# Prefix loads through one queue in order of use, seven token buffers, and one S5 block to a w_ada tile

**Profile.** How to read it: one execution, slowest core, us unless ns; L and a number is a source line. 1 busy time by engine, 2 the same in 40 slices (tenths; PEclk the granted TensorE clock), 3 DMA queues, 4 the chain that set the end, 5 groups by cost and what they waited for, 6 DMA issues and landing times.

```text
span 2038.4 us, 24529 instructions; the slowest of 8 cores (2016.7 to 2038.4 us)
## 1 busy us (share of the span) xinstructions
PE 1794.1 (88%) x8880; PEld 857.2 (42%) x8880; DVE 678.8 (33%) x1296; ACT 407.7 (20%) x725; POOL 307.4 (15%) x444
## 2 busy tenths in 40 slices
PE   2265798899799998898988999999999999999996
PEld 1132454354343443344554444444443444444442
DVE  1564438507641414132354101113300001332038
ACT  3422525425512210211035000000000000000012
POOL 0336016405530112131000000000000000000000
PEclk8676899899899998998998999999999999999998
DMA  9986574445589757746126644334047443321543
GB/s 216 184 151 166 147 142 89 81 82 97 96 183 168 146 99 130 134 93 192 47 52 102 116 83 76 70 63 93 1 79 139 83 81 67 65 47 26 98 102 147
DMA packets 44534, 215.55 MB, mean 106 GB/s; under 512 B 21488, under 2 KB 21744, under 8 KB 27264
## 3 DMA queue, kind: packets, MB, share of 16 engines
q0 software_dynamic: 14432, 159.46, 45.1%
q1 hardware_dynamic: 29984, 54.52, 7.9%
HBM read 360.56 MB, written 12.85 MB: 183 GB/s over the span
## 4 chain that ended last, share of the span: by engine, by line
PE 70%; DMA 14%; DVE 6%; issue 4%; POOL 3%; ACT 2%; SPq 1%; DVEq 0%; POOLq 0%; ACTq 0%
PE bank L1079 29%; PE bank L1094 14%; PE bank L919 5%; PE bank L1022 5%; PE bank L788 5%; PE bank L911 4%; DMA ring<-w_ada 3%; DMA T<-ks 2%; DMA ring<-w_qk 2%; DMA ring<-w_vg 2%; PE bank L722 2%; DMA wgu<-w_gu 2%; PE bank L982 1%; DVE r_s L1574 1%; DMA xs<-xm 1%
## 5 line engine op out<-in xcount | busy, mean ns | idle before, releaser
L1079 PE MATMUL bank<-h2T,wgu 128*128 128x512 bf16 x2816 | 613.1, 381 | 4.4 <-DMA wgu<-w_gu 4.4
L1079 PEld LDWEIGHTS bank<-h2T,wgu 128*128 128x128 bf16 x2816 | 276.2, 98 | 340.6 <-issue 11.2
L1094 PE MATMUL bank<-wd,act 128*128 128x512 bf16 x1152 | 249.0, 379 | 0.0
L1758 DVE TENSOR_TENSOR act<-bank,sgb 128x512 bf16<-128x512 f32 x88 | 60.9, 692 | 552.4 <-PE bank L1079 552.4
L1352 ACT ACTIVATE sgb<-bank 128x512 bf16<-128x512 f32 x88 | 52.5, 597 | 803.8 <-PE bank L1079 803.8
L1094 PEld LDWEIGHTS bank<-wd,act 128*128 128x128 bf16 x1152 | 112.6, 98 | 136.1
L679 POOL DMA_DIRECT2D wgu<-w_gu x44 | 23.2, 528 | 747.8 <-PE bank L1079 676.7
L1765 DVE TENSOR_TENSOR dt<-bank,g2bc 128x512 f32<-128x512 f32 x96 | 66.4, 691 | 175.8 <-PE bank L1094 173.6
L796 PE MATMUL bank<-ring,hp 128*128 128x512 bf16 x512 | 121.1, 392 | 0.0
L911 PE MATMUL bank<-hm,ring 128*128 128x512 bf16 x512 | 115.5, 387 | 4.1 <-DMA ring<-w_qk 4.1
L919 PE MATMUL bank<-ring,hm 128*128 128x512 bf16 x512 | 112.1, 379 | 2.0 <-DMA ring<-w_vg 2.0
(11 more groups left out here) (208 smaller groups left out, 1808.5 us busy)
## 6 DMA issues: line engine op xcount, KB each, us to landing
ring<-w_ada POOLq DMA_DIRECT2D x24, 2048.0 KB, 18.5
wgu<-w_gu POOLq DMA_DIRECT2D x44, 1024.0 KB, 9.6
wd<-w_dn POOLq DMA_DIRECT2D x8, 2304.0 KB, 17.1
xs<-xp SPq DMA_DIRECT2D x8, 1024.0 KB, 18.9
ring<-w_kv POOLq DMA_DIRECT2D x4, 2048.0 KB, 26.0
ring<-w_qk POOLq DMA_DIRECT2D x4, 2048.0 KB, 23.6
ring<-w_vg POOLq DMA_DIRECT2D x4, 2048.0 KB, 29.9
ring<-w_out POOLq DMA_DIRECT2D x4, 2048.0 KB, 18.2
```

The source lines that it names most:

```text
L1079: ins = e.matmul(t.b[i % 8][:], t.wgu[f % 3][:, j, kc, :], t.h2T[kc][:, g * 512:(g + 1) * 512], start=(kc == 0), stop=(kc == 15))
L1094: ins = e.matmul(t.b[i % 8][:], t.act[fi][:, tt * 128:(tt + 1) * 128], w[:, fi, :], start=(fi == 0), stop=(fi == n - 1))
L1758: e.tensor_tensor(t.act[q // 2][:, (q % 2) * 512:(q % 2) * 512 + 512], t.b[ffn_index(part, 2 * q + 1) % 8][:], t.sgb[k % 2][:], op=ALU.mul ...
```

**Old kernel.**

| quantity | value |
|---|---|
| median of 3 runs (range) | 2034.14 us (2033.28 to 2037.14) |
| profiled execution | 2039.49 us |
| its span, slowest core (all cores) | 2038.4 us (2016.7 to 2038.4) |
| PE busy | 1794.1 us, 88% |
| DVE / ACT / POOL busy | 33% / 20% / 15% |
| queue of GpSimd (q0), queue of SyncE (q1) | 159.46 MB, 54.52 MB |

**Reference program.**

```python
mod = (cond @ w_ada[layer] + b_ada[layer])[:, None, :]
sh1, sc1, g1, sh2, sc2, g2 = jnp.split(mod, 6, axis=-1)
h = rms_norm(x, norm1_w[layer]) * (1.0 + sc1) + sh1
proj = h @ w_in[layer]
q, k, v, g, u = jnp.split(proj, [D_RET, 2 * D_RET, 3 * D_RET, 4 * D_RET], axis=-1)
...
ret = head_group_norm(retention(q, k, v), ret_norm_w[layer])
ssm = s5_scan(u, s5_a_re[layer], s5_a_im[layer], s5_log_step[layer], s5_b_re[layer],
              s5_b_im[layer], s5_c_re[layer], s5_c_im[layer], s5_d[layer])
...
x = x + g1 * mix
h = rms_norm(x, norm2_w[layer]) * (1.0 + sc2) + sh2
gate, up = jnp.split(h @ w_gate_up[layer], 2, axis=-1)
x = x + g2 * ((jax.nn.silu(gate) * up) @ w_down[layer])
return rms_norm(x, final_norm_w)
```

**Modification.** The prefix tiles move from the queue of SyncE to that of GpSimd and stand there between the `w_ada` tiles, two ahead of each of the first four; they have seven buffers, four of them in the room of `hm`, which is written only later. SyncE issues the S5 parameters first. Loads of `w_ada` tiles 3 and 4 are issued ahead of the C powers; tiles 5 to 7 and `w_u` come between C powers in another order. TensorE builds S5 blocks 0 to 6 after `w_ada` tiles 2 to 7 (blocks 2 and 3 after tile 4) and block 7 after the second `w_u` tile; before, blocks 0 to 4 stood ahead of tiles 5 to 7, block 5 after tile 7, and blocks 6 and 7 among the `w_u` tiles. VectorE and ScalarE follow the same order. The tiles of `xm` stay on the queue of SyncE and now start once the last of these `w_ada` tiles has landed, instead of once `w_u` has.

```diff
--- before.py
+++ after.py
@@ -129,8 +129,10 @@
     t.w1o = [m(f"w1o{i}", [128, 1024], BF16) for i in range(2)]; t.ko = [m(f"ko{i}", [16, 8, 128], BF16) for i in range(2)]
     t.Dd = m("Dd", [16, 1024], BF16)
     t.xs.append(m("xs2", [128, D]))
+    m = Map(nc, zone + 32768)
+    t.xs += [m(f"xs{i}", [128, D]) for i in range(3, 7)]
     m = Map(nc, ring + 16384 * (SLOT["A", 8] % 3))
-    t.xm = [m(f"xm{i}", [128, D]) for i in range(2)] + t.xs[2:]
+    t.xm = [m(f"xm{i}", [128, D]) for i in range(2)] + t.xs[2:3]
     m = Map(nc, vb)
     t.vb = [m(f"vb{i}", [128, 4, 8, 16]) for i in range(2)]
 
@@ -248,7 +250,7 @@
     def slots(name, k):
         return [nc.alloc_semaphore(f"{name}{i}") for i in range(k)]
 
-    s.d_ring = slots("d_ring", 3); s.d_xs = slots("d_xs", 3); s.d_st = slots("d_st", 2); s.d_mat = slots("d_mat", 2)
+    s.d_ring = slots("d_ring", 3); s.d_xs = slots("d_xs", 7); s.d_xm = slots("d_xm", 3); s.d_st = slots("d_st", 2); s.d_mat = slots("d_mat", 2)
     s.d_xres = slots("d_xres", 8); s.d_q = slots("d_q", 1)
     s.d_wgu = slots("d_wgu", 3); s.d_wd = slots("d_wd", 2); s.d_wl = slots("d_wl", 4); s.d_out = slots("d_out", 2)
     return s
@@ -343,12 +345,20 @@
 
 XB = (3, 4, 5)
 
-LATE = {2: 6, 5: 7}
+LATE = {1: 7}
 
 
 def token_tile(t, i):
 
-    return (t.xs if i < 8 else t.xm)[i % 3]
+    return t.xs[i % 7] if i < 8 else t.xm[i % 3]
+
+
+def token_sem(s, i):
+    return s.d_xs[i % 7] if i < 8 else s.d_xm[i % 3]
+
+
+def tokens_landed(e, s, i):
+    e.wait_ge(token_sem(s, i), 16 * (i // 7 + 1 if i < 8 else (i - 8) // 3 + 1))
 
 
 def normed_out(e, s, j):
@@ -402,24 +412,13 @@
     e = nc.sync
     e.dma_start(out=t.cT[:], in_=d.cT[:]).then_inc(s.d_c, 16)
 
-    def tokens(i):
-        if i >= 3:
-            e.wait_ge(s.n1_xn, i - 2)
-        src = d.xp if i < 8 else d.xm
-        e.dma_start(out=token_tile(t, i)[:], in_=src[(i % 8) * 128:(i % 8 + 1) * 128, :]).then_inc(s.d_xs[i % 3], 16)
-
-    tokens(0)
-    for x, y in ((t.n1w, d.n1w), (t.n2w, d.n2w), (t.badaT, d.b_adaT)):
-        e.dma_start(out=x[:], in_=y[:]).then_inc(s.d_cond, 16)
-    tokens(1); tokens(2)
     for x, y in ((t.Are, d.A_re), (t.Aim, d.A_im), (t.dtt, d.LS)):
         e.dma_start(out=x[:], in_=y[:]).then_inc(s.d_lam, 16)
     e.dma_start(out=t.E[:], in_=d.E.rearrange("p (a b) -> p a b", b=32)).then_inc(s.d_lam, 16)
-    for i in range(3, 6):
-        tokens(i)
+    for x, y in ((t.n1w, d.n1w), (t.n2w, d.n2w), (t.badaT, d.b_adaT)):
+        e.dma_start(out=x[:], in_=y[:]).then_inc(s.d_cond, 16)
     for x, y in ((t.Bre, d.B_re), (t.Bim, d.B_im), (t.Cre, d.C_re), (t.Cim, d.C_im)):
         e.dma_start(out=x[:], in_=y.rearrange("p (a b) -> p a b", b=16)).then_inc(s.d_s5, 16)
-    tokens(6); tokens(7)
     for x, y in ((t.pmask, d.pmask), (t.tri, d.tri), (t.rnw, d.rnw), (t.bglu, d.bglu), (t.kscale, d.kscale), (t.vdecay, d.vdecay)):
         e.dma_start(out=x[:], in_=y[:]).then_inc(s.d_small, 16)
 
@@ -432,11 +431,17 @@
         e.dma_start(out=d.w1s[cc], in_=t.w1o[i][:]).then_inc(s.d_st[i], 16)
         e.dma_start(out=d.ks[cc], in_=t.ko[i][:]).then_inc(s.d_st[i], 16)
 
+    def tokens(i):
+        if i >= 9:
+            e.wait_ge(s.pe_ada, 7)
+        if i >= 11:
+            e.wait_ge(s.n1_xn, i - 2)
+        e.dma_start(out=token_tile(t, i)[:], in_=d.xm[(i - 8) * 128:(i - 7) * 128, :]).then_inc(token_sem(s, i), 16)
+
     for cc in range(6):
         store(cc)
 
-    landed(e, s, "U", 0)
-    e.wait_ge(s.pe_ada, 7)
+    landed(e, s, "A", 7)
     for i in range(8, 16):
         tokens(i)
     store(6); store(7)
@@ -512,19 +517,20 @@
             w = d.w_glu if kind == "GLU" else src[kind][i]
         e.dma_start(out=t.ring[q % 3][:], in_=w).then_inc(s.d_ring[q % 3], 16)
 
-    def tokens_landed(i):
-        e.wait_ge(s.d_xs[i % 3], 16 * (i // 3 + 1))
+    def tokens(i):
+        if i == 7:
+            e.wait_ge(s.n1_xn, 1)
+        e.dma_start(out=token_tile(t, i)[:], in_=d.xp[i * 128:(i + 1) * 128, :]).then_inc(token_sem(s, i), 16)
+
 
     e.dma_start(out=t.identb[:], in_=d.ident[:]).then_inc(s.d_identb, 16)
-    load(0)
-    tokens_landed(2)
-    load(1)
-    tokens_landed(5)
-    load(2)
+    for a in range(3):
+        tokens(2 * a); tokens(2 * a + 1)
+        load(a)
     e.dma_start(out=t.Dd[:], in_=d.Ddiag[:]).then_inc(s.d_Dd, 16)
-
-    tokens_landed(7)
-    load(3)
+    tokens(6); tokens(7)
+    load(3); load(4)
+
     e.wait_ge(s.d_s5, 64)
     e.tensor_scalar(t.Crn[:], t.Cre[:], -1.0, None, op0=ALU.mult).then_inc(s.cneg, 1)
     e.wait_ge(s.cneg, 1)
@@ -554,12 +560,16 @@
         pb(e.tensor_tensor(y[:], C(t.Cim), W(t.PWre), op=ALU.mult)); pb.sync()
         e.tensor_tensor(t.CLb[cc % 2][1][:], x[:], y[:], op=ALU.subtract).then_inc(s.clb, 1)
 
-    for cc in range(5):
-        c_powers(cc)
-        load(4 + cc)
-    c_powers(5); c_powers(6)
-    c_powers(7)
-    tokens_landed(13)
+    c_powers(0); c_powers(1)
+    load(5)
+    c_powers(2); c_powers(3)
+    load(6)
+    c_powers(4)
+    load(7)
+    c_powers(5)
+    load(8)
+    c_powers(6); c_powers(7)
+    tokens_landed(e, s, 13)
     load(10)
     e.wait_ge(s.n1_xn, 16)
     load(9)
@@ -763,14 +773,12 @@
 
     e.wait_ge(s.crep, 1)
     e.wait_ge(s.d_identb, 16)
-    for a, tiles, blocks in ((0, (0,), ()), (1, (1, 2, 3), ()), (2, (4, 5), ()), (3, (6, 7), ()), (4, (), ()),
-                             (5, (), (0,)), (6, (), (1, 2)), (7, (), (3, 4))):
-        for i in tiles:
-            normed(i)
+    for a, blocks in enumerate(((), (), (0,), (1,), (2, 3), (4,), (5,), (6,))):
+        if a < 4:
+            normed(2 * a); normed(2 * a + 1)
+        ada(None, a)
         for cc in blocks:
             s5_matrices(cc)
-        ada(None, a)
-    s5_matrices(5)
 
     def u_tile(r, i):
         cg, j = divmod(i, 16)
@@ -1102,7 +1110,7 @@
     e.activation(t.condb[:], t.cT[:], AF.Silu).then_inc(s.condb, 1)
 
     def square(i):
-        e.wait_ge(s.d_xs[i % 3], 16 * (i // 3 + 1))
+        tokens_landed(e, s, i)
         if i:
             e.wait_ge(s.n1_sq, i)
         e.activation(t.junk[:], token_tile(t, i)[:], AF.Square, accum_out=t.ssq[:, i:i + 1]).then_inc(s.n1_sq, 1)
@@ -1130,27 +1138,23 @@
             else:
                 e.copy(t.ko[i][:, k - 1::2, :], t.b[6 + q % 2][0:16, :].rearrange("p (a b) -> p a b", a=4)).then_inc(s.prep, 1)
 
-    square(0); square(1); square(2)
+    square(0)
     e.wait_ge(s.d_lam, 64)
     e.activation(t.dtt[:], t.dtt[:], AF.Exp).then_inc(s.p_act, 1)
-
-    def token_tiles(a):
-        for i in (2 * a, 2 * a + 1):
-            normed(i)
-            if i + 3 < 8:
-                square(i + 3)
-
-    token_tiles(0)
     e.wait_ge(s.p_dve, P_EA)
     e.activation(t.mag[:], t.eA[:], AF.Exp).then_inc(s.p_act, 1)
-    token_tiles(1)
+    square(1)
     e.wait_ge(s.p_dve, P_F)
     e.activation(t.PWim[:], t.eF[:], AF.Sin, scale=TWO_PI).then_inc(s.p_act, 1)
     e.activation(t.eA[:], t.eF[:], AF.Abs).then_inc(s.p_act, 1)
     e.wait_ge(s.p_act, 4)
     e.activation(t.PWre[:], t.eA[:], AF.Sin, scale=-TWO_PI, bias=t.halfpi[:, 0:1]).then_inc(s.p_act, 1)
-    token_tiles(2); token_tiles(3)
-    for cc in range(6):
+    for i in range(6):
+        normed(i)
+        square(i + 2)
+    s5_matrices(0)
+    normed(6); normed(7)
+    for cc in range(1, 7):
         s5_matrices(cc)
     square(8)
 
@@ -1504,32 +1508,33 @@
         e.wait_ge(s.n1_tr, 2 * i + 2)
         e.tensor_copy(t.hm[:, 8:16, c:c + 128], bank_bf(t, XB[(2 * i + 1) % 3]).rearrange("p (a b) -> p a b", a=8)).then_inc(s.n1_hv, 1)
 
+    magnitudes()
     normed(0)
+    turns()
+    normed(1)
     e.wait_ge(s.d_cond, 48)
     ada(0)
-    normed(1); normed(2)
-    magnitudes()
-    normed(3)
+    input_matrices()
+    normed(2); normed(3)
     ada(1)
-    turns()
+    b_powers(0)
     normed(4); normed(5)
     ada(2)
-    input_matrices()
+    b_powers(1)
     normed(6); normed(7)
-    b_powers(0)
     ada(3)
     e.wait_ge(s.n1_h, 16)
     for fc in range(8):
         modulate(t.hp, fc, s.modp)
-    b_powers(1)
+    b_powers(2)
     ada(4)
-    b_powers(2)
+    b_powers(3)
     ada(5)
     for fc in range(8, 12):
         modulate(t.hp, fc, s.modp)
-    b_powers(3)
+    b_powers(4)
     ada(6)
-    b_powers(4); b_powers(5)
+    b_powers(5); b_powers(6)
     ada(7)
     for fc in range(12, 16):
         modulate(t.hp, fc, s.modp)
@@ -1537,8 +1542,8 @@
         normed(i)
         if i > 8:
             second_half(i - 1)
-        if i in (8, 11):
-            b_powers(6 if i == 8 else 7)
+        else:
+            b_powers(7)
     second_half(15)
     normed_out(e, s, 30); normed_out(e, s, 31)
     for fc in range(16):
```

**Outcome.** Change in run time: +0.85%.

The changed kernel takes 2057.3 us against 2036.9 us, medians of 7 runs each. The ratio is 1.0085 [1.0070, 1.0101]: it is 0.85% slower. The profiled execution took 2057.56 us, its slowest core (core 3) 2056.4 us.

What follows compares the result with a forecast made beforehand. DMA traffic and waits for it were taken to bound the kernel where the change acts; products on xm start about 18 us earlier, so 2034 less 18 gives 2016 us, 2002 to 2032 in 8 cases of 10.

Steps and rivals of the forecast that it cites:

- DMA traffic and waits for it set the pace, not TensorE: Where the change acts: DMA traffic and waits for it were taken as the bound, with TensorE 20 to 60% busy.
- the sum: Loads up to the first w_kv load: w_ada and token tiles, w_u, six xm tiles; issue at about 198 us, not 215.6.
- Eight w_ada tiles at about 15 us and eight token tiles at 4 to 5 make some 157 us: Loads ahead of the prefix products: these transfer times were added to put the eighth w_ada tile at some 157 us.
- GpSimd's wait for token tiles left a single ring load in flight: Early w_ada loads: removing this wait, 27 us in one place, queues three loads; a tile costs nearer 15.0 than 18.3 us.
- the gain of 18 us: Products on xm were to start about 18 us earlier and, later stages keeping their lengths, the end too.
- The first xm tile moves from 185.2 us to the landing of the eighth w_ada tile, and three xm tiles are in by the start of the prefix products: SyncE's xm loads: first tile to start at some 157 us, beside w_u; prefix products only 5 to 10 us earlier.
- The strongest other way: S5 stores land later, three C-power waits each delay a ring load 10 us more: 2044 us; slower given 0.11.

**Why the prediction was wrong.**

I forecast 2016 us, 2002 to 2032, with 0.78 for faster; the change made the kernel 0.85% slower (2057.3 against 2036.9 us).

**The main cause.** The new order puts VectorE's S5 input matrices ahead of token tile 2, and the loads that they wait for now land late, at 69 us (S5 parameters) and 88 us (small vectors), because they share the DMA engines with a queue of large loads that is kept full. VectorE stands 42 us, the second w_ada product moves from 56 to 94 us, and the loads that wait for its ring buffer stop with it. Two runs show it from both ends. With the rest of the large loads held until the small ones were in, all else as changed, the kernel took 2036.8 us, 0.9983 of before instead of 1.0085. With the loads as late as they were and only VectorE's two waits moved behind the work that they held up, it took 2045.9 us, 1.0020. Moving the first wait alone did little (2053.6 and 2057.4 us): the second then held the same work until 117 us.

The waits are not the whole loss up to the products on the prefix. Their first one (median of the eight cores) moved from 187 to 225 us; with the small loads first it came back to 200 us, with the two waits moved to 209 us. What was left there was made up, fully in the first of these runs and in part in the second, by shorter prefix products.

**Step by step.**

- "DMA traffic and waits for it set the pace, not TensorE": right only up to the second w_ada product, and there the waits that mattered were for transfers of 16 to 256 KB, for none of which the sum had a price. From that product to the first on the prefix, the changed kernel's chain of 135 us holds 70 us of VectorE, 46 us of TensorE and no load or store; before, 38 us of w_ada loads and 19 us of an S5 store stood in this stretch. TensorE's 20 to 60% busy holds for the page's first four slices; in the next two it was busy 70 and 90%.
- "Eight w_ada tiles at about 15 us and eight token tiles at 4 to 5 make some 157 us": this is the step that failed. It adds up transfer times and puts at nothing the time for which a load waits for its buffer. The rate was right: by 88 us eight token tiles and four w_ada tiles were in, where the same sum gives 92 to 100. But a ring of three buffers lets a load out only when TensorE has used an older tile. I took that for granted and never followed what the product of the second tile waits for: token tiles 2 and 3, which VectorE now norms after the input matrices, 42 us later than the work alone asks for. The fifth w_ada tile went out at 99 us with the engines nearly idle from 88, the eighth at 182, and its product ran at 214, not near 157. With the small loads first it still ran only at 193.
- "The S5 parameters first on their own queue" stood in the change and I read it as harmless. They are issued earlier, the last S5 parameter at 8 us instead of 36, and land later, at 69 instead of 56.
- "GpSimd's wait for token tiles left a single ring load in flight", and the gain of 18 us was to start from its removal: the changed queues and buffers with the old orders of compute took 2051.3 us, 1.0046 of before. The removed wait brought nothing by itself; by that kernel's chain, and not isolated, the reason is that token tiles now land behind w_ada tiles.
- "The first xm tile moves from 185.2 us to the landing of the eighth w_ada tile, and three xm tiles are in by the start of the prefix products": the first half overlooked that SyncE issues the xm tiles behind the stores of S5 blocks 0 to 5. In all eight kernels the first xm tile went out within 1.1 us of the last of these stores, in the changed one at 216.0 us, 17 us after the eighth w_ada tile had landed. The second half came true in the changed kernel, with the prefix products late themselves. From their first to the first on xm, median of the eight cores, it took 55 us instead of 69, so 14 of the 38 us lost came back there; this gain goes with the new orders of compute, not with the xm tiles. With the new queues and the old orders the stage took 71 us, and with the new orders and the small loads first it took 56 us, although there the first xm tile landed at 205 us, after the first product on the prefix (201.7, slowest core). What in the orders shortens it was not isolated; two S5 blocks stood in this stage before and one stands there now.
- The strongest other way, that the full queue makes the S5 stores late and GpSimd's C powers hold back the ring loads, to 2044 us: late small transfers were the right mechanism, the place was wrong and the price too small. The loads of parameters came first. Letting the ring loads out ahead of more C powers did not help (2063.7 us). Once the parameters were early, the store of S5 block 0 took 33 us behind three ring loads and delayed the sixth w_ada product; this is read from that kernel's chain and was not isolated.

The new orders of compute, with one S5 block to a w_ada tile, are no cost in themselves on these queues: with the small loads first the kernel took 0.9983 of the time before with them (2036.8 us), and 1.0055 with the old ones (2054.7 us). On the queues of before they were not run.

**What to carry to other kernels.**

Before a queue is filled, list the small transfers that run beside it, and price each by a row where the engines are as full as they will be, not as they were. Then follow each engine's new order from its first wait for such a transfer to what stands behind it: here a deep prefetch delayed just the loads and stores that an in-order engine was made to wait for. The queue of an engine that only issues transfers has an order too: the xm tiles stood behind six blocks of stores. A load that waits for a ring buffer is paced by whatever the consumer of that buffer waits for, so a sum of transfer times is only a lower bound.

**What the runs showed of the hardware that I had not expected.**

Size hardly tells when a small transfer lands beside a full queue: in the changed kernel 256 KB issued at 8 us took 61.1 us and 16 KB issued at 27 us took 61.0 us, and the same 16 KB took 5.1 us with the large loads held back and 89.3 us with the large queue kept full longer.

VectorE's small operations cost several times more while GpSimd computes. One multiplication of 128x32 float32, in the changed kernel, where GpSimd stands still:

```profile
71.30 0.19 DVE L1415 TENSOR_TENSOR s_tB<-s_Are 128x32 f32<-128x32 f32 x1
```

and in the kernel with both VectorE waits moved, where GpSimd computes C powers beside it:

```profile
81.51 1.08 DVE L1415 TENSOR_TENSOR s_tB<-s_Are 128x32 f32<-128x32 f32 x1
```

The input matrices took 11 us in the first case and 23 in the second. In the kernel before they ran beside C powers too and took 23 us, so the price could have been read there. The Trainium skill ("SBUF — State Buffer", SBUF: two separate sides) states that VectorE, in operations with two SBUF inputs, and GpSimd share a pair of ports which one instruction holds at a time, the other waiting; the two rows agree in kind, with 0.19 us alone and 1.08 us beside GpSimd's work.
